# Another order of the slots in an expert's block, and part of the final sum on TensorE

### Which function is being tuned?

```python
def hmoe(xn, ...):                       # T = 576 tokens, D = 1024
    g_top, g_idx = top_1(softmax(xt @ w_group_router + b_group_router))
    e_top, e_idx = top_2(softmax(expert logits of that group))
    weights = g_top * (e_top / sum(e_top))
    for each group of experts:           # w_gate, w_up (1024 x 256), w_down (256 x 1024) per expert
        hg = silu(xt @ w_gate) * (xt @ w_up)
        y = y + (hg * weight of the token for that expert) @ w_down
h = h + hmoe(rmsnorm(h, norm_ffn), ...)
return rmsnorm(h, norm_final), ...
```

### What was edited?

The iota rows that turn a rank into a slot hold the ranks in another order: within each half of 32 slots, consecutive ranks go to different runs of four slots, for the even expert counted upward and for the odd one downward. At the end, the second result rows of tiles 0, 3 and 4 are added by TensorE through an identity matrix into the PSUM tile of the last pair; VectorE adds those of tiles 1 and 2. The spreading of the norm weights over the partitions (a matmul with a row of ones, and a copy) moves from behind the last pair to before the last pair's gate/up, into another pair of PSUM banks.

```diff
@@ -274,6 +274,7 @@
         io = sb("io", [P, NT, NE], at=zone_b + 4 * D)
         ig = sb("ig", [P, NT, NG])
         rowid = sb("rowid", [P, 2, NT])
+        RUN = 4
         iob = sb("iob", [P, B])
         iox = sb("iox", [P, XB])
         iobr = sb("iobr", [P, B])
@@ -336,6 +337,7 @@
         yo = [sb(f"yo{i}", [P, D]) for i in range(2)]
         assert place[0] <= slot_at[6] + SLOT
 
+        SUM_FIRST, SUM_LAST = (0, NPT), (NPT - 1,)
         ps = ctx.enter_context(nc.psum_tensor("ps", [P, 8, 512], F32))
         pair = [ps[:, 0:2, :], ps[:, 2:4, :]]
         TB, UB = 4, 6
@@ -685,11 +687,17 @@
             for k in range(2):
                 c(pool.iota(rowid[:, k, :], pattern=[[2 * P, NT]], base=k + 1, channel_multiplier=2,
                             allow_small_or_imprecise_dtypes=True))
-            for const, n in ((iob, B), (iox, XB)):
-                c(pool.iota(const[:, :], pattern=[[1, n]], base=0, channel_multiplier=0,
-                            allow_small_or_imprecise_dtypes=True))
-            c(pool.iota(iobr[:, :], pattern=[[-1, B]], base=B - 1, channel_multiplier=0,
+            c(pool.iota(iox[:, :], pattern=[[1, XB]], base=0, channel_multiplier=0,
                         allow_small_or_imprecise_dtypes=True))
+            for const, base, sign in ((iob, 0, 1), (iobr, B - 1, -1)):
+                row = const[:, :].rearrange("p (h g c j) -> p g h c j", h=2, g=RUN, c=2)
+                for g in range(RUN):
+                    for j0, j1, q in ((0, g, RUN - g), (g, RUN, 0)):
+                        if j1 > j0:
+                            c(pool.iota(row[:, g, :, :, j0:j1],
+                                        pattern=[[sign * B // 2, 2], [sign, 2], [sign * 2 * RUN, j1 - j0]],
+                                        base=base + sign * (2 * g + 2 * RUN * q), channel_multiplier=0,
+                                        allow_small_or_imprecise_dtypes=True))
             c(pool.iota(iop[:, :], pattern=[[0, 1]], base=0, channel_multiplier=1,
                         allow_small_or_imprecise_dtypes=True))
             c.sync()
@@ -1106,6 +1114,8 @@
                     block_t(i + 2)
                 silu(i + 1)
                 residual_rows(i + 1)
+            act.wait_ge(lp_full, 1)
+            copy(nlb[:, :].rearrange("p (a c) -> p a c", a=2), ps[:, TB:TB + 2, :]).then_inc(nm_in, 1)
 
             nx = act.value_load(xinfo[0:1, XB:XB + 1], min_val=0, max_val=XP)
             c.sync()
@@ -1121,8 +1131,6 @@
                         act.activation(si[:, :], ps[:, 0, 0:DE], ACT.Silu, scale=xg[0][:, D:D + 1]).then_inc(e_si, 1)
                         residual(yb[0], xg[0], curf[:, 0:1], e_xm)
 
-            act.wait_ge(lp_full, 1)
-            copy(nlb[:, :].rearrange("p (a c) -> p a c", a=2), ps[:, UB:UB + 2, :]).then_inc(nm_in, 1)
             for i in range(NT):
                 n = ND if i == NPT else P
                 act.wait_ge(hf_ready, i + 1)
@@ -1760,14 +1768,12 @@
                 hv = y2[i][0:n, 0, :].rearrange("p (a c) -> p a c", a=2)
                 tt(hv, hv, ps[0:n, b:b + 2, :], ALU.add).then_inc(hf_ready, 1)
 
-            for i in range(3):
-                add_rows(i)
+            add_rows(1)
             add_last_pair(0)
-            add_rows(3)
             add_last_pair(1)
             dve.wait_ge(nm_in, 33)
+            add_rows(2)
             last_norm(dve, 0)
-            add_rows(4)
             add_last_pair(2)
             last_norm(dve, 1)
             for i in range(3, NT):
@@ -2231,6 +2237,15 @@
                     pe.wait_ge(wd_in[e % SLOTS], 16 * (e // SLOTS + 1))
                 down(hT[i % 2], [wd[e % SLOTS] for e in (2 * i, 2 * i + 1)]).then_inc(dn_full, 1)
 
+            def norm_rows():
+
+                pe.wait_ge(gx_ready, NP)
+                pe.wait_ge(hot_last, 2)
+                pe.wait_ge(nm_in, 32)
+                for o in range(2):
+                    ins = mm(ps[:, TB + o, :], ones_row[:, :], nlb[0:1, o * 512:(o + 1) * 512], start=True, stop=True)
+                ins.then_inc(lp_full, 1)
+
             pe.wait_ge(lg_ready, NT)
             experts_t(0)
             experts_gate_up(0)
@@ -2246,6 +2261,8 @@
                 experts_down(i)
                 if i == 0:
                     experts_t(2)
+                if i == NP - 2:
+                    norm_rows()
                 if i + 1 < NP:
                     experts_gate_up(i + 1)
 
@@ -2253,6 +2270,7 @@
             nx = pe.value_load(xinfo[0:1, XB:XB + 1], min_val=0, max_val=XP)
             with pe.If(nx > 0):
                 pe.wait_ge(yb_ready, NP)
+                pe.wait_ge(nm_in, 33)
                 with pe.Fori(0, XP) as j:
                     with pe.If(nx > j):
                         pe.wait_ge(e_xg, j * 16 + 16)
@@ -2266,21 +2284,35 @@
                         down(hT[0], wd[0:2]).then_inc(e_y, 1)
                         pe.wait_ge(e_yb, j + 2)
 
-            pe.wait_ge(hot_last, 2)
-            pe.wait_ge(nm_in, 32)
-            for o in range(2):
-                ins = mm(ps[:, UB + o, :], ones_row[:, :], nlb[0:1, o * 512:(o + 1) * 512], start=True, stop=True)
-            ins.then_inc(lp_full, 1)
-            pe.wait_ge(yb_ready, NP)
-            for t in range(NT):
+            def second_rows(t, start):
+
                 n, b = ND if t == NPT else P, 2 * (t % 4)
-                if t == 3:
-                    pe.wait_ge(nm_in, 33)
-                if t >= 4:
-                    pe.wait_ge(hf_ready, t - 3)
+                pe.wait_ge(x_in[t], 32)
+                for o in range(2):
+                    ins = mm(ps[0:n, b + o, :], ident[0:n, 0:n], y2[t][0:n, 1, o * 512:(o + 1) * 512],
+                             start=start, stop=not start)
+                return ins
+
+            def last_pair_rows(t):
+
+                n, b = ND if t == NPT else P, 2 * (t % 4)
                 for o in range(2):
                     ins = mm(ps[0:n, b + o, :], hot_l[t][:, 0:n], yb[(NP - 1) % 2][:, o * 512:(o + 1) * 512],
-                             start=True, stop=True)
+                             start=t not in SUM_FIRST, stop=t not in SUM_LAST)
+                return ins
+
+            second_rows(0, True)
+            pe.wait_ge(yb_ready, NP)
+            pe.wait_ge(hot_last, 1)
+            for t in range(NT):
+                if t == 2:
+                    pe.wait_ge(nm_in, 33)
+                if t == NPT:
+                    pe.wait_ge(hf_ready, t - 3)
+                    second_rows(t, True)
+                ins = last_pair_rows(t)
+                if t in SUM_LAST:
+                    ins = second_rows(t, False)
                 ins.then_inc(lp_full, 1)
```

### Where does the old version spend its time?

How to read it: one execution, slowest core, us unless ns; L and a number is a source line. 1 busy time by engine, 2 the same in 40 slices (tenths; PEclk the granted TensorE clock), 3 DMA queues, 4 the chain that set the end, 5 groups by cost and what they waited for, 6 DMA issues and landing times.

```text
span 844.5 us, 11935 instructions
## 1 busy us (share of the span) xinstructions
PE 783.3 (93%) x4952; PEld 611.3 (72%) x4952; DVE 315.7 (37%) x524; ACT 255.8 (30%) x445; POOL 79.2 (9%) x125
## 2 busy tenths in 40 slices
PE   4999999999999999999999999999999997987882
PEld 4999888999998899999999998876433332332230
DVE  6423255665264451212265554145121121111127
ACT  5316344554401143421322121221233131311212
POOL 3000001000203210000000000111211111110002
PEclk9999999999999999999999999999899998999996
DMA  8421231112416443133125229677999999999964
GB/s 247 120 89 54 97 99 50 51 50 62 164 50 207 143 150 100 55 96 100 51 82 180 100 65 422 262 284 281 335 391 421 417 420 419 421 412 408 411 271 142
DMA packets 68600, 172.74 MB, mean 205 GB/s; under 512 B 12451, under 2 KB 41635, under 8 KB 58246
## 3 DMA queue, kind: packets, MB, share of 16 engines
q1 hardware_dynamic: 61558, 153.82, 49.2%
q0 software_dynamic: 6992, 18.21, 5.9%
HBM read 161.50 MB, written 17.90 MB: 212 GB/s over the span
## 4 chain that ended last, share of the span: by engine, by line
PE 78%; DMA 12%; SPq 4%; DVE 3%; issue 2%; ACT 1%; POOLq 0%; POOL 0%; ACTq 0%; DVEq 0%
PE ps L1797 51%; DMA wgu<-w_up 7%; PE ps L2163 7%; PE ps L2181 4%; DMA wd<-w_down 2%; PE ps L1872 2%; SPq L440 2%; DMA y<-moe_results 2%; SPq L449 1%; PE ps L1933 1%; PE ps L2154 1%; PE ps L2116 1%; PE ps L1992 1%; PE ps L2081 1%; DMA moe_results<-yb,slotd 1%
## 5 line engine op out<-in xcount | busy, mean ns | idle before, releaser
L1797 PE MATMUL ps<-xh,wh 128*128 128x288 f32 x800 | 175.5, 298 | 1.1 <-ACT vlo L906 1.1
L1797 PE MATMUL ps<-xh,wl 128*128 128x288 f32 x800 | 173.5, 295 | 0.0
L1797 PE MATMUL ps<-xl,wh 128*128 128x288 f32 x800 | 173.3, 295 | 0.0
L1157 DVE TENSOR_TENSOR wl<-raw,wh 128x2048 fp32r<-128x2048 f32 x36 | 83.0, 2305 | 173.3 <-ACT wh L797 173.2
L2163 PE MATMUL ps<-wgu,gx 128*64 128x512 f32 x512 | 117.9, 611 | 16.7 <-DMA wgu<-w_up 15.9
L1797 PEld LDWEIGHTS ps<-xh,wh 128*128 128x128 f32 x800 | 129.3, 188 | 4.5 <-issue 4.2
L1797 PEld LDWEIGHTS ps<-xh,wl 128*128 128x128 f32 x800 | 129.4, 188 | 0.0
L1797 PEld LDWEIGHTS ps<-xl,wh 128*128 128x128 f32 x800 | 129.3, 188 | 0.0
L2163 PEld LDWEIGHTS ps<-wgu,gx 128*64 128x64 f32 x512 | 39.2, 141 | 91.7 <-issue 90.6
L797 ACT CAST wh<-raw 128x2048 fp32r<-128x2048 f32 x36 | 68.7, 1907 | 56.1 <-PE ps L1797 30.8
L2181 PE MATMUL ps<-wd,hT 128*64 128x512 f32 x256 | 60.2, 614 | 9.2 <-DVE hT L1678 8.2
(11 more groups left out here) (347 smaller groups left out, 957.8 us busy)
## 6 DMA issues: line engine op xcount, KB each, us to landing
wd<-w_down SPq DMA_DIRECT2D x32, 1024.0 KB, 19.9
raw<-w_in SPq DMA_DIRECT2D x26, 1024.0 KB, 5.3
wgu<-w_gate SPq DMA_DIRECT2D x22, 1024.0 KB, 18.4
wgu<-w_up SPq DMA_DIRECT2D x22, 1024.0 KB, 22.7
wgu<-w_gate SPq DMA_DIRECT2D x20, 512.0 KB, 12.6
wgu<-w_up SPq DMA_DIRECT2D x20, 512.0 KB, 19.4
raw<-w_gla_out SPq DMA_DIRECT2D x4, 1024.0 KB, 5.3
raw<-w_o SPq DMA_DIRECT2D x4, 1024.0 KB, 5.1
```

The lines of the kernel that those rows point to most:

```text
L1157: tt(wl[par][:, :], raw[par][:, :], wh[par][:, :].bitcast(F32), ALU.subtract).then_inc(lo_ready, 1)
L1797: last.append(mm(out, left(a, k), right(b, k, o), start=k == 0 and n == 0, stop=k == k_tiles - 1 and n == 2))
```

### How long did it take before?

| | |
|---|---|
| time, median of three runs | 844.67 us (843.04 to 846.08) |
| the profiled execution, its own time | 846.37 us |
| its span in the profile | 844.5 us |
| TensorE busy | 783.3 us, 93% of the span |
| VectorE busy | 315.7 us, 37% |
| ScalarE busy | 255.8 us, 30% |
| GpSimd busy | 79.2 us, 9% |
| hardware queue of DMA (weights) | 153.82 MB, 49.2% of 16 engines' span |
| software queue of DMA (gathers, scatters, states) | 18.21 MB, 5.9% |

### Faster or slower?

The edit hardly moved the run time (+0.28%).

| | before | after |
|---|---|---|
| median of 20 runs each | 845.67 us (842.52 to 849.71) | 848.00 us (846.37 to 851.88) |
| ratio, 95% interval | | 1.0028 (1.0015 to 1.0040) |
| the profiled execution, its own time | 846.37 us | 847.94 us |
| its span | 844.5 us | 846.2 us |
| TensorE's wait for w_up, 560 us to the end | 15.9 us | 8.7 us |

Of the 7.2 us by which the waits for w_up fell, 2.8 belong to the last gate/up, whose two waits now lie hidden behind the one for the norm weights.

The account below looks back on a forecast made before the run. The weight stream sets the pace late in the expert stage, VectorE the tail. Gains of 2 (balance), 3.5 (adds) and 1.5 us (earlier start), less about 1 (norm rows), take 6 us off 844.67: 839.0 us, range 834 to 844.

Parts of the forecast that it names:

- the price of the moved norm matmuls: On TensorE before the last gate/up: waiting for ones row and norm weights delays it; less about 1 us in the sum.
- about 1 us: Last gate/up on TensorE: its delay if the norm weights land by 803 us.
- about 5: Last gate/up on TensorE: its delay in us if the norm weights land only with the last expert weights.
- The balance of the DMA engines: Last weights and last scatter: dealing an expert's rows over all runs of four evens out lagging engines; about 2 us.
- The second rows on TensorE: Tail: three of five adds move from VectorE to TensorE, 3.5 us, and first norms start earlier, 1.5 us.
- three adds taken off VectorE: Tail: three of five adds, about 1.2 us each, move to TensorE; 3.5 us off VectorE's chain.
- earlier first sums: Tail: tile 2's add no longer stands ahead of the first sums, so first norms start earlier; 1.5 us.
- The way to slower: Norm weights land after the last weights, gate/up slips 8 us, balance gives nothing, tail saves 5: about 848 us; slower: 0.07.

### Why was the prediction wrong?

**The main cause.** The prediction was 6 us faster, 839.0; the kernel became 2.3 us slower, 848.00 against 845.67. The norm matmuls, which spread the norm weights over the partitions, were moved ahead of the last pair's gate/up on TensorE, but the norm weights that they read were still loaded behind the last expert weights in the same queue. The last gate/up stands behind them in TensorE's program, so it waited, too: 11.51 us for 4 KB, landed at 805.09. Without the norm matmuls ahead of it, its two halves had their own weights by 795.23 and 800.32. With the norm matmuls put back in the tail and the rest of the change kept, the kernel took 835.56 us: the move cost 12.4 us. With the load issued ahead of the last weights instead, it took 836.52 us, so the late load is the reason. From kernel to kernel the steps are -6.0 us for the slots, -4.2 for the second rows and +12.4 for the move. They sum to the whole because each starts where the one before ended, so the sum is no check. Put on the kernel before by itself, the move cost 9.7 us (855.43 against 845.76): its price depends on what stands around it.

**The step that failed: the price of the moved norm matmuls.** The prediction saw the wait and priced it at "about 1 us" if the weights landed by 803 and "about 5" if they landed with the last expert weights, and took the cheap case for the sum. The load was issued behind the expert weights, and the trace shows what that means: it landed 16.8 us after its issue, 9.9 us after the ones row that the matmuls need as well. Issued 16.6 us earlier, ahead of the last weights, it was there in time. Even "about 5" was too little, for two reasons. It measured the delay against the old start of the last gate/up, 802.98, although the balance was to make that start earlier; without the wait it is 795.23, so the slip is 13.7 us. And it left out the clock: behind the wait the granted clock was 0.50, and the norm matmuls and the last gate/up took 3.75 and 9.26 us instead of the full-speed 1.98 and 7.3, 3.7 us more. The last gate/up ended 14.2 us later than with the norm matmuls left in the tail. The tail, which no longer held the norm matmuls, gave 1.9 us back, a gain for which the prediction had no term, and that leaves 12.3 in the traces, for the 12.4 of the times.

**The balance of the DMA engines: right in kind, too small.** The prediction gave the new slot order about 2 us, from engines that lag at the end of the weights. With the slot order alone the kernel took 839.77 us against 845.76, 6.0 us. I had read only the lag at the very end; weights came late before that, too: TensorE's waits for the up weights (w_up) fell from 15.9 to 11.4 us, and by 3 to 4.5 us over all the runs. The rest of the 6.0 is not split. With only the ranks from 32 up dealt, the kernel took 838.76 us against 846.65, so the gain comes from the rows beyond the first 32 of an expert, which all lay in the same few runs of slots before. That they overloaded some engines is inferred. If each expert's 64 slots belong to eight engines in runs of four, slots 32 apart sharing one, the busiest engine has 108 rows before and 82 after. A row costs 8256 bytes, in and out, and 26 rows are 8 us at a sixteenth of the 417 GB/s of the weight stream, an estimate; the runs gave 6 to 8. Filling the odd expert upward leaves the 108 as they are, and changed nothing (845.30 against 844.82 us).

**The second rows on TensorE: right in the total, not in the split.** The prediction had 3.5 us for three adds taken off VectorE and 1.5 for earlier first sums, 5 together. Added to the slot order, with the norm matmuls in the tail, they took the kernel from 839.77 to 835.56 us, 4.2. In that kernel the first sum with the last pair starts at 815.32, where with VectorE adding all tiles it stood behind tile 2's add and started at 818.12, 2.8 us later; the last norm starts at 829.22 instead of 833.60, 4.4 us earlier. So by these two profiles the earlier first sum gave 2.8 us and the rest of the chain 1.6.

**The way to slower.** The prediction named it, late norm weights and 848 us, and gave slower by over 0.3% a chance of 0.07 and within 0.3% one of 0.18. The measured 0.28% lies at the border of the two. That the time came out at 848 is luck: the way had 8 us for the slip, nothing for the balance and 5 for the tail, where 12.4, 6.0 and 4.2 were measured. The chance of late norm weights was too low: the prediction itself says that the load is issued behind the last weights.

### What carries over to other kernels?

When work is moved earlier in an engine's program, move its inputs' loads with it: look up where each of them stands in its queue, and count the delay against the start that the next instruction will have after the rest of the change, and at the clock that TensorE will have behind the wait (0.50 here). Count what the work costs where it stands, as well: the norm matmuls took 1.9 us of the tail, and with their load issued early they cost more than that ahead of the last gate/up, which then ended 2.8 us later, in part at a clock of 0.50 (836.52 us, against 835.56 with them left in the tail). And when gathers with empty slots share the DMA engines with a weight stream, try spreading the full slots evenly: a share of busy engines that fell in steps at the end of the stream, from 0.71 to 0.13 over 10 us, was the sign here.

### What was not expected of the hardware?

- Slots 32 apart in the same half of 64, and not slots 64 apart, behave as if they shared a DMA engine: filling both experts upward changed nothing (845.30 against 844.82 us), spreading the ranks from 32 up gained 7.9 us (838.76 against 846.65).
- A load of 4 KB took 16.8 us from issue to landing behind the weights, while the engines moved 416 and 390 GB/s from 794 to 802 and 186 from 802 to 806.
- TensorE's granted clock fell to 0.50 not only in the wait of 11.5 us, but also, from 796 to 802, in the run with the early load, whose wait ahead of the norm matmuls was 1.55 us; gate/up took 9.41 us there. With the slot order alone it was 0.57 from 790 to 794, behind waits of 1.09 and 0.67 us, and down took 5.35 us. Waits of 1.4 us ahead of the gate/up halves, in the run with the norm matmuls back in the tail, left it at 1.00, so the length of the last wait alone does not tell.
